# Attention steps of a hybrid decoder block: the new unit's scores moved from first to last on TensorE

## The diff under test

In each step of the loop the block that makes the scores of unit s, with the waits ahead of it, moves from the head of the step to behind the sum over values of unit s-5. The order was: scores of s, transposes of s-3, sum of s-5. It becomes: transposes of s-3, sum of s-5, scores of s. No instruction is added or removed, and the lists of the other engines stay as they are.

```diff
             for s in range(len(UNITS) + 13):
                 qb, in_qb = divmod(s, STEP_QB)
-                if s < len(UNITS):
-                    if s == HEADS:
-                        pe.wait_ge(S("q_zeroed"), 3)
-                        pe.wait_ge(S("q_moved"), 2)
-                    if s == 2:
-                        pe.wait_ge(S("hid_T_done"), 1)
-                    query_keys(s)
                 if s == 6:
                     compress_out()
...
                     m.then_inc(S("pv_done"), 1)
+                if s < len(UNITS):
+                    if s == HEADS:
+                        pe.wait_ge(S("q_zeroed"), 3)
+                        pe.wait_ge(S("q_moved"), 2)
+                    if s == 2:
+                        pe.wait_ge(S("hid_T_done"), 1)
+                    query_keys(s)
                 if s in C_AT:
```

## The computation

```python
s = einsum(q, k) * dh ** -0.5          # scores, 128 queries x n keys
s = where(mask, s, -inf)
p = softmax(s)                         # group A: with a sink in the sum
o = einsum(p, v)                       # sum over values, 64 columns
# group B adds three gated branches: compressed, selected, window (512)
mixed = concat(o_A, o_B);  x = x + mixed @ w_out
```

## Where the time went without the edit

| what | value |
| --- | --- |
| median of 3 runs | 1549.58 us |
| the profiled execution | 1548.63 us, span 1546.7 us |
| PE (TensorE matmul) busy | 1511.4 us, 98% |
| DVE (VectorE) busy | 1222.8 us, 79% |
| ACT (ScalarE) busy | 621.4 us, 40% |
| granted TensorE clock, mean | 0.999 |
| the attention steps | from about 126 to 264 us of the span |

### Profiler output for the unedited kernel

One profiled execution on the slowest core, in us unless ns is written; L12 is line 12 of the kernel. 1 busy time (PEld: TensorE's weight loads), 2 busy tenths in 40 slices (PEclk: granted clock), 3 DMA queues, 4 the chain that ended last, 5 costly groups with the idle time before them and its releaser, 6 DMA issues.

```text
span 1546.7 us, 22540 instructions
## 1 busy us (share of the span) xinstructions
PE 1511.4 (98%) x8457; PEld 1344.1 (87%) x8457; DVE 1222.8 (79%) x2273; ACT 621.4 (40%) x1038; POOL 508.7 (33%) x336
## 2 busy tenths in 40 slices
PE   7999999999999999999999999999999999999997
PEld 6777888889889999998888888999999999999996
DVE  5565886439999999984677666989888889888885
ACT  6226665342222346563333333333333333333334
POOL 0012100244655720002111111656555556555520
PEclk9999999999999999999999999999999999999999
DMA  7311002233322658989898989999999999999971
GB/s 307 143 55 56 1 1 99 82 130 113 128 76 80 178 151 316 334 302 367 301 302 287 314 290 327 353 377 363 358 374 357 369 369 358 376 359 358 371 247 68
DMA packets 148508, 378.85 MB, mean 245 GB/s; under 512 B 11792, under 2 KB 76688, under 8 KB 145456
## 3 DMA queue, kind: packets, MB, share of 16 engines
q1 hardware_dynamic: 100544, 202.01, 37.7%
q0 software_dynamic: 37200, 138.56, 24.4%
q10 hardware_dynamic: 10656, 36.85, 6.4%
HBM read 338.50 MB, written 38.86 MB: 244 GB/s over the span
## 4 chain that ended last, share of the span: by engine, by line
PE 67%; DVE 25%; DMA 4%; issue 2%; ACT 2%; SPq 0%; DVEq 0%; ACTq 0%
PE bank L1743 30%; PE bank L1404 28%; DMA a_e<-act_dram 2%; PE bank L1600 2%; DVE oh L1315 2%; DVE oh L1318 2%; DVE gp L1320 2%; DVE gp L1323 2%; DVE cand L1253 1%; PE bank L1586 1%; DVE d_lo L1304 1%; PE bank L1510 1%; DVE key L1208 1%; DVE work L1228 1%; DVE ti L1227 1%
## 5 line engine op out<-in xcount | busy, mean ns | idle before, releaser
L1404 PE MATMUL bank<-h_hi,d_hi 128*128 128x384 f32 x1024 | 348.5, 340 | 3.3 <-DVE d_lo L1304 2.3
L1404 PE MATMUL bank<-h_lo,d_hi 128*128 128x384 f32 x1024 | 346.2, 338 | 0.0
L1404 PE MATMUL bank<-h_hi,d_lo 128*128 128x384 f32 x1024 | 346.0, 338 | 0.0
L1743 PE MATMUL bank<-u_hi,w_hi_e 128*128 128x512 f32 x768 | 300.6, 391 | 4.3 <-DVE u_lo L1299 4.3
L1743 PE MATMUL bank<-u_lo,w_hi_e 128*128 128x512 f32 x768 | 300.2, 391 | 0.0
L1743 PE MATMUL bank<-u_hi,w_lo_e 128*128 128x512 f32 x768 | 299.2, 390 | 0.0
L543 POOL DMA_INDIRECT p_in<-rows,p_row x128 | 159.4, 1245 | 407.5 <-DVE p_dot L1342 188.2
L543 POOL DMA_INDIRECT p_in<-up,p_row x128 | 171.3, 1338 | 193.2 <-DVE p_dot L1342 97.4
L1404 PEld LDWEIGHTS bank<-h_hi,d_hi 128*128 128x128 f32 x1024 | 192.5, 188 | 7.3 <-DVE d_lo L1304 3.2
L1404 PEld LDWEIGHTS bank<-h_lo,d_hi 128*128 128x128 f32 x1024 | 192.5, 188 | 3.2
L1404 PEld LDWEIGHTS bank<-h_hi,d_lo 128*128 128x128 f32 x1024 | 192.4, 188 | 0.0
(11 more groups left out here) (264 smaller groups left out, 2381.4 us busy)
## 6 DMA issues: line engine op xcount, KB each, us to landing
d_raw<-down SPq DMA_DIRECT2D x128, 512.0 KB, 5.8
u_raw<-up SPq DMA_DIRECT2D x128, 512.0 KB, 6.4
gates_dram<-ev ACTq DMA_DIRECT2D x12, 2048.0 KB, 6.9
g_e<-gates_dram SPq DMA_DIRECT2D x32, 768.0 KB, 9.7
w_raw<-wts SPq DMA_DIRECT2D x9, 2048.0 KB, 8.2
act_dram<-f_act ACTq DMA_DIRECT2D x59, 192.0 KB, 4.1
a_e<-act_dram SPq DMA_DIRECT2D x59, 192.0 KB, 5.5
xt<-x_in SPq DMA_DIRECT2D x2, 2048.0 KB, 11.0
```

Of the source, the lines that this page charges most:

```text
L1404: m = nc.tensor.matmul(out, a, b, start=(n == 0 and j == 0), stop=(n == last and j == 2))
L1743: m = nc.tensor.matmul(bank[2 * b + half][:], w[e % 3][:, tok], u[:, half * COLS:(half + 1) * COLS], start=(e == 0 and j == 0), stop=(e == ...
```

## Forecast, written ahead of the run

The prediction took TensorE to set the pace in the attention and to bound the next stage; 11 us for odd steps, 2 us for the first query block and 4 us for VectorE's extra work made 17 us, so 1566 us, range 1556 to 1577.

## On the chip

New time over old: 1.0188, so slower.

The changed kernel took 1578.20 us, the median of 4 runs (1575.96 to 1580.84), against 1549.47 us before (4 runs, 1547.61 to 1550.53): 28.7 us more. The ratio is 1.0188, with a 95% interval of 1.0174 to 1.0203. The profiled execution took 1575.96 us.

What follows compares the result with a forecast made beforehand.

Steps and rivals of the forecast that it cites:

- the direction: Whole kernel: slower, at chance 0.88, against 0.05 for faster and 0.07 for within 0.2%.
- the mechanism of the odd steps: Odd attention steps: scores, maximum, exponential and ScalarE's copy, about 1.45 us, outlast TensorE's one step of cover, 1.16 us.
- the stall of an odd step: TensorE, odd attention steps: about 0.3 us each, taken for all 36 at n of 256 and over, 11 us.
- the first query block: Attention's first block: steps shorter than their chain, already limited by other engines; 2 us added for its 12 odd steps.
- VectorE's share: Attention: VectorE's merging, compressed branch and splits, hidden before, now delay a maximum or even step's copy; 4 us, a guess.
- The rival: Attention: earlier transposes and sums release copies earlier, engines settle shifted with copies in time; 1549 us (within 0.2%: chance 0.07).

## Looking back

### Why the direction was right and the size too small

**The main cause.** In step s, ScalarE (odd steps) or VectorE (even ones) copies out the transposes of unit s-3, but in its list the copy stands behind the exponential (ScalarE) or the maximum (VectorE) of unit s. With the scores of unit s last in TensorE's step these come nearly a step later, the copy with them, and the transposes of step s+2, which need the bank that it frees, stand still. With both copies moved ahead of the new unit's work and TensorE's order left as changed, the kernel took 1557.9 us instead of 1578.2: 20.3 of the 28.7 us came back. At the same mean granted clock, 0.995, a run of the changed kernel took 1575.96 us and two with both copies first took 1557.71 and 1560.01 us, so 16 to 18 us came back apart from the clock. No run put the copies first in the unchanged kernel; there the transposes waited 3.5 us in all for both copies, so the same edit would bring an estimated 3.5 us there at most. The Trainium skill, PSUM — Partial Sum Buffer, section "Engine vs sequencer instructions", states that the queues of ScalarE and VectorE are strictly first in, first out. The trace agrees: a copy whose transposes stand ahead of the scores closed at 173.06 us began only at 174.24 us, behind an exponential that had begun at 173.78 us.

**Right: the direction, and the mechanism of the odd steps.** The prediction was slower by 17 us, because the chain of scores, maximum, exponential and copy outlasts the one step of cover that is left in odd steps. The chain is in the trace with its parts, and in regular steps of the later blocks the delay grows by 0.48 us in one step and by nothing in the next.

**Mis-sized: the stall of an odd step.** It was put at 0.3 us, with 0.1 to 0.2 us for the two handovers to and from TensorE. They took 173.32 - 173.06 = 0.26 us and 174.76 - (174.24 + 0.38) = 0.14 us, together 0.40 us, and the stall is 0.48 us. The cover measured 1.22 us, a little more than the 1.16 us that was taken. For 36 odd steps 0.48 us is 17 us instead of 11. About 13 us came (by the starts of the transposes 13.2 us, by the mask matmuls 12.3 us), since steps with side work do not follow the regular pattern.

**Wrong: the first query block.** It was given 2 us for its 12 odd steps, because other engines limited it already. It lost 7.2 us between its first and last unit. The premise was half true: before, TensorE and ScalarE were about equally busy there (20.90 and 20.33 of the 24 us from 126 to 150 us), and a step that nothing held up took 145.93 - 145.31 = 0.62 us, so one step covers least just there. In the changed kernel the last odd step of the block took 153.60 - 152.29 = 1.31 us, and its transposes waited 0.51 us for ScalarE's copy. With both copies first, this block ended 1.7 us late instead of 7.7. Part of the loss can be the granted clock, which fell within this block; from its 0.98, 0.50 and 0.67 in three stretches of 4 us, from 130 to 142 us, that is an estimated 3.4 us at most.

**Underrated: VectorE's share.** The even steps were given 4 us for side work alone, and only ScalarE's copy was in the sum of the regular steps. Moving ScalarE's copy alone brought back 9.5 us, VectorE's as well another 10.7. The even steps looked harmless in the changed kernel, probably since each odd stall gave VectorE the time it lacked; with ScalarE's stall gone the even steps' loss rose from 8.4 to 15.7 us.

**The sum against the runs.** Forecast 2 + 11 + 4 = 17 us; in the traces, by the starts of the transposes, 7.0 us in the first block, 13.2 us in the other odd steps and 5.1 us in the other even ones make the attention's 25.3 us. So the two terms that failed are the first block, 5 us short, and the odd stall, 2 us short in all; the guess for the even steps was near by luck, as the trace with ScalarE's copies first shows. Behind the attention the span lost 2.2 us more. There TensorE's lag behind its starts before does not grow evenly: it rises where the granted clock fell (0.57 from 584 to 588 us, 0.76 and 0.81 from 968 to 976 us; 1.00 at the same work before), and falls back by 2 us between. In the run with the scores between the transposes and the sum, the clock stayed at 1.00 there, and the lag only went from 12.2 to 12.5 us. The medians differ by 28.7 us; 1578.2 us lies just outside the range, 1556 to 1577 us.

**The rival fell.** It said that earlier transposes release the copies earlier, and that the engines settle with the copies in time, for 1549 us. The transposes did stand ready earlier, but a copy could not use it from behind the new unit's work in its list: those issued at 173.12 us, 0.39 us long, were copied from 174.24 us on.

**Open.** With both copies first, 7.3 us stay against the unchanged kernel (1557.9 against 1550.7 us). They sit in steps with side work: a merge of VectorE ahead of a copy (stalls of 1.61 and 1.23 us), the compressed branch's copy behind an exponential (1.27 us), and a granted clock that fell after such stalls. Which of these is worth what was not tried.

### What to carry to other kernels

When one engine's order within a pipelined step changes, turn the other engines' lists to match: each should take first what is ready first. Here that took back most of the loss, and the change still did not pay (1557.9 against 1550.7 us). Count the cover of a dependence in the other engine's work between its two ends, and put the handovers into the chain; here 1.70 us of chain against 1.22 us of cover cost 0.48 us in every second step. A wait row of the weight loads and one of the matmuls can be one stall under two names, as the row of 22.6 us that fell to 2.5 us shows; moving the supposed releaser decides.

### What the hardware showed that was not expected

The granted clock fell in the attention of the changed kernel and not in the profiled execution before. Busy time by stretch in the changed kernel (the granted clock is the third figure from the end):

```profile
126.00:130.00 4.00, 2.63 (x20) 1.84 (x19) 2.04 (x8) 3.68 (x9) 0.00 (x0) 1.00 0.00 0
130.00:134.00 4.00, 3.07 (x32) 2.67 (x31) 1.46 (x7) 1.69 (x9) 0.00 (x0) 0.98 0.00 0
134.00:138.00 4.00, 3.28 (x18) 2.81 (x17) 2.08 (x8) 1.35 (x7) 0.00 (x0) 0.50 0.79 257
138.00:142.00 4.00, 3.81 (x24) 3.20 (x22) 1.68 (x8) 2.09 (x11) 0.00 (x0) 0.67 0.65 267
142.00:146.00 4.00, 2.22 (x18) 1.81 (x18) 3.03 (x11) 2.63 (x11) 2.52 (x2) 1.00 0.01 2
```

The first three of these stretches in the kernel before:

```profile
126.00:130.00 4.00, 2.46 (x22) 2.14 (x22) 2.43 (x11) 3.54 (x9) 0.00 (x0) 1.00 0.00 0
130.00:134.00 4.00, 3.46 (x37) 3.06 (x36) 2.88 (x12) 2.06 (x10) 0.00 (x0) 1.00 0.00 0
134.00:138.00 4.00, 3.91 (x37) 3.56 (x37) 2.54 (x13) 3.56 (x18) 0.00 (x0) 1.00 0.95 318
```

From 134 to 138 us it was 0.50, which is 1.2 GHz, after 8 us in which TensorE was busy for 2.63 and 3.07 of 4 us each; the kernel before had 1.00 there, after 2.46 and 3.46. In the traces of the three other changed kernels it fell in the attention as well, for example to 0.50 from 146 to 150 us with only ScalarE's copies first. The Trainium skill, TensorE: Matmul & The Clock Gate, section "What's actually happening", states that there are two levels, 1.2 and 2.4 GHz; the row of 0.50 agrees with the lower one.

What such falls cost can be estimated from the nine runs of the unchanged kernel: the two with a mean clock of 0.999 took 1548.18 and 1549.14 us, the three with 0.995 took 1551.55 to 1553.83 us, some 3 to 4 us for the same program. The changed kernel's runs had 0.989 to 0.995, from 1580.84 us at 0.989 to 1575.96 us at 0.995. At 0.995 in both it is 22 to 24 us slower than the unchanged kernel, of the 28.7 us between the medians; so an estimated 4 to 7 us of its loss may be clock. That the stalls gave this clock away fits the rows and is not shown, as no run had the stalls without the fall.
